# A two-layer decoder step: sample rows first, retention states by heads, mixed rows over the spent input, pages from the first macro on

## The chip, the cores and the metric

The kernel runs on 1 core of one Trainium2 chip. The metric is the device time of one execution in microseconds (us), the median of several runs. One execution was also traced; it has a time of its own.

## The reference, cut to what matters

512 prompt tokens and 8 sample tokens (one per sequence, each with 4096 tokens of past) go through two layers with shared weights. All is float32. The first layer is the one that the change is about:

```python
def even_mixer(h, pos, s0, k_past, v_past, w_in, w_out, ...):
    proj = h @ w_in                                   # 1024 -> 4608 columns
    rq, rk, rv, rg, dq, dk, dv = jnp.split(proj, EVEN_SPLITS, axis=-1)
    rq = rope(rq, pos); rk = rope(rk, pos)            # 4 heads of 128
    ro, s_fin = retention(rq, rk, rv, s0)             # state S = gamma S + k^T v, o = q S
    ro = head_group_norm(ro) * silu(rg)
    dq = rope(rms_norm(dq, qg), pos); dk = rope(rms_norm(dk, kg), pos)
    do = diff_attn(dq, [k_past, dk], [v_past, dv], ...)   # (softmax(q1 k1) - lam softmax(q2 k2)) v
    do = rms_norm(do, sub_g) * (1.0 - lam_init)
    return concat([ro, do]) @ w_out, s_fin, dk, dv
```

For samples, `k_past` and `v_past` are pages of 128 tokens, found by a page table: 8 sequences x 32 pages of keys and as many of values, 256 KB each. The retention state of a sample is 4 heads x 128 x 256 numbers; it is read, updated and written back (4.2 MB each way for the 8 samples). After the mixer comes a squared-ReLU MLP, then a second layer (a gated MLP over chunks of 128 tokens, and another MLP).

## The kernel before, in words

Every product is made of three: each operand is split into a rounded high part and the rest (`xg_hi`, `xg_lo`, `w_hi`, `w_lo`), and high x high, high x low and low x high are added. Weights arrive in chunks of 512 KB into `raw`; ScalarE rounds them (`hi`, L481), the rest is subtracted by `lo` (L488), on POOL for chunks 3 to 12 and on VectorE otherwise (`LO_SWITCH`).

**Input projection.** 18 macros of 256 columns (macros 0 to 5: the queries, keys and values of the attention; 6 to 9: queries and keys of the retention; then value and gate of each retention head in turn). Each macro has five tiles: t = 0 to 3 are 128 prompt tokens each, t = 4 is the 8 sample rows. `natural` (L1441 to L1455) multiplies a tile, two PSUM banks take turns, ScalarE copies a tile out (`evacuate`, L744 to L789).

**The written order.** `plan()` fills `AFTER[m, t]`: which further steps stand behind tile (m, t). All engines run through the same list, each with its part of a step, so an engine that waits in a step holds back all that stands behind it on that engine, PE's next tile too. The steps:

- `rope` (macros 0 to 3) norms and rotates a macro's five tiles on VectorE (L1064 to L1087), with a square and a root on ScalarE (L797, L799); `rot` does it for macros 6 to 9; `turn` transposes the result.
- `kv_step(j)`: two key pages. POOL multiplies a page by the query that `qb` has spread over the partitions (L633), VectorE adds up (L1138). A sequence's softmax runs in `soft1`, `maxT`, `maxB`, `soft2`, `soft3`; `LAG` steps later PE multiplies with the value pages, four at a time (L1495), then `pvO` and `pvT`. There are 8 page buffers of keys and 8 of values; SP loads a page when a buffer's last use is counted (`keys_in`, `values_in`). The last four of each lie over `xT`, which is kept in DRAM meanwhile (`x_kept`). Steps start behind macro 3, one per tile up to macro 4, two per tile from macro 5. Those that are left stand behind the last tile.
- `dA`, `dE`, `dT`, `dB`: one attention unit (128 queries of a head) as scores (L1540), exponentials (L844), mixing and transposes (L1185, L1549), and product with values (L1556); 16 units, one per tile from macro 6; `dnorm` norms the rows.
- `rA`, `rB`, `rS`, `rC`: retention of one head, 128 tokens at a time, under the tiles of macros 11 to 17.
- `sx` and `st`: only behind the last tile. SP loads the samples' states (L566) over the spent `xg`; per sample PE makes the new term (L1519), VectorE updates the state (L1149), PE multiplies it with the queries (L1527).

`qb`, `snew`, `dB`, `rB`, `maxT`, `maxB` and `pvT` all write the one PSUM bank `OUT`; each waits until its last content was read (`OUT_FILL`).

**Behind the list** come the norm of the samples' retention outputs (L1241 to L1258), twelve blocks of mixed rows, each four transposes on PE (L1422), a copy on ScalarE (L913) and a subtraction on VectorE (L1279, L1281), then the samples' columns, and only then the output projection (`wide`, L1639 to L1641, all later phases use it too).

## Time and profile before

| | us |
|---|---|
| median of 3 runs | 2041.03 (2038.61 to 2042.01) |
| the profiled execution | 2045.41 |
| its span, first to last instruction | 2043.6 |
| PE busy | 1882.8 (92%) |
| VectorE (DVE) busy | 909.9 (45%) |
| POOL busy | 636.0 (31%) |
| ScalarE (ACT) busy | 568.6 (28%) |

Times in the trace count from the first instruction. A busy PE is not PE at its peak, since products are pipelined and their ends are modelled. The granted clock is given as a share of full speed. Idle time of an engine that others do not wait for costs nothing, so the table above says little; the stages below say more.

### The profile page before, as it was taken

What the parts mean: (1) busy time and instruction counts of PE and PEld (TensorE: products, weight loads), DVE (VectorE), ACT (ScalarE), POOL (GpSimd) and SP (SyncE); (2) the same over time, 40 slices, a digit from 0 to 9 for tenths busy, and PEclk for the clock granted to TensorE, in tenths of its full rate; (3) what the DMA queues carried; (4) which work ended last, traced back from release to release, by engine and by line L of the source; (5) the groups of instructions that cost most, each with busy time, mean ns of one, the idle gap of its engine ahead of it and who ended that gap; (6) DMA issues with size and microseconds to landing.
All of it is one profiled execution on the core that took longest, in us unless ns stands there. A gap on an engine that the chain in (4) does not pass through costs nothing.

```text
span 2043.6 us, 35465 instructions
## 1 busy us (share of the span) xinstructions
PE 1882.8 (92%) x14237; PEld 1683.9 (82%) x14237; DVE 909.9 (45%) x1155; ACT 568.6 (28%) x915; POOL 636.0 (31%) x510
## 2 busy tenths in 40 slices
PE   4967888899998799999999999979999999999998
PEld 4855555555554599999999899879999999999997
DVE  2577676665552544332333423393323443323331
ACT  4422333322231232221222232303313333212221
POOL 1388554777740013300431100023304224102400
PEclk8988898999996799999999999979999999999999
DMA  6258686899997223332323322202322232332221
GB/s 206 92 165 270 232 258 207 315 335 356 337 320 243 94 83 94 99 92 90 92 93 93 95 63 82 67 10 74 101 86 92 89 98 83 104 91 86 92 93 63
DMA packets 218268, 287.95 MB, mean 141 GB/s; under 512 B 12977, under 2 KB 149762, under 8 KB 217858
## 3 DMA queue, kind: packets, MB, share of 16 engines
q1 hardware_dynamic: 215306, 281.95, 41.8%
q10 hardware_dynamic: 2208, 2.75, 0.4%
q0 software_dynamic: 624, 1.44, 0.4%
q8 instruction: 90, 1.47, 0.3%
q14 instruction: 40, 0.33, 0.0%
HBM read 274.89 MB, written 11.21 MB: 140 GB/s over the span
## 4 chain that ended last, share of the span: by engine, by line
PE 81%; DVE 8%; DMA 3%; ACT 3%; SPq 2%; issue 2%; POOL 1%; ACTq 0%; DVEq 0%
PE ps L1639 18%; PE ps L1641 18%; PE ps L1640 18%; PE ps L1449 6%; PE ps L1451 5%; PE ps L1450 5%; PE ps L1495 4%; DMA vbuf<-in_cache_v 2%; DVE Sc L1138 1%; PE ps L1540 1%; POOL kbuf L633 1%; PE ps L1706 1%; PE ps L1422 1%; PE ps L1527 1%; PE ps L1519 1%
## 5 line engine op out<-in xcount | busy, mean ns | idle before, releaser
L488 DVE TENSOR_TENSOR w_lo<-raw,w_hi 128x1024 fp32r<-128x1024 f32 x238 | 334.7, 1414 | 498.2 <-ACT w_hi L481 497.1
L1639 PE MATMUL ps<-xg_hi,w_hi 128*128 128x260 f32 x1408 | 398.6, 283 | 0.5 <-DVE sTs L1409 0.5
L1641 PE MATMUL ps<-xg_hi,w_lo 128*128 128x260 f32 x1408 | 398.4, 283 | 0.0
L1640 PE MATMUL ps<-xg_lo,w_hi 128*128 128x260 f32 x1408 | 397.3, 282 | 0.0
L633 POOL TENSOR_TENSOR kbuf<-kbuf,Qb 128x512 f32<-128x512 f32 x256 | 344.4, 1373 | 141.0 <-DMA kbuf<-in_cache_k 140.9
L481 ACT ACTIVATE w_hi<-raw 128x1024 fp32r<-128x1024 f32 x248 | 259.1, 1054 | 460.9 <-PE ps L1641 413.0
L1449 PE MATMUL ps<-w_hi,xg_hi 128*128 128x256 f32 (+1 forms) x1200 | 352.4, 294 | 21.8 <-DVE w_lo L488 9.4
L1450 PE MATMUL ps<-w_lo,xg_hi 128*128 128x256 f32 (+1 forms) x1200 | 344.6, 287 | 0.0
L1451 PE MATMUL ps<-w_hi,xg_lo 128*128 128x256 f32 (+1 forms) x1200 | 344.2, 287 | 0.0
L1641 PE MATMUL ps<-h_hi,w_lo 128*128 128x260 f32 x1024 | 289.3, 283 | 0.0
L1639 PE MATMUL ps<-h_hi,w_hi 128*128 128x260 f32 x1024 | 289.1, 282 | 0.0
L1640 PE MATMUL ps<-h_lo,w_hi 128*128 128x260 f32 x1024 | 288.3, 282 | 0.0
L1639 PEld LDWEIGHTS ps<-xg_hi,w_hi 128*128 128x128 f32 x1408 | 265.7, 189 | 0.6 <-DVE sTs L1409 0.5
L1641 PEld LDWEIGHTS ps<-xg_hi,w_lo 128*128 128x128 f32 x1408 | 265.7, 189 | 0.0
L1640 PEld LDWEIGHTS ps<-xg_lo,w_hi 128*128 128x128 f32 x1408 | 265.5, 189 | 0.1
L1449 PEld LDWEIGHTS ps<-w_hi,xg_hi 128*128 128x128 f32 (+1 forms) x1200 | 210.3, 175 | 59.3 <-issue 41.8
L1450 PEld LDWEIGHTS ps<-w_lo,xg_hi 128*128 128x128 f32 (+1 forms) x1200 | 210.5, 175 | 7.0
L1451 PEld LDWEIGHTS ps<-w_hi,xg_lo 128*128 128x128 f32 (+1 forms) x1200 | 210.1, 175 | 7.4
L1641 PEld LDWEIGHTS ps<-h_hi,w_lo 128*128 128x128 f32 x1024 | 192.7, 188 | 0.0
L1639 PEld LDWEIGHTS ps<-h_hi,w_hi 128*128 128x128 f32 x1024 | 192.7, 188 | 0.0
L1640 PEld LDWEIGHTS ps<-h_lo,w_hi 128*128 128x128 f32 x1024 | 192.5, 188 | 0.0
L665 POOL TENSOR_TENSOR tmp<-tmp 128x520 f32<-128x520 f32 x64 | 66.2, 1056 | 405.6 <-DVE tmp L1343 405.6
(274 smaller groups left out, 2543.0 us busy)
## 6 DMA issues: line engine op xcount, KB each, us to landing
kbuf<-in_cache_k SPq DMA_DIRECT2D x256, 256.0 KB, 4.5
vbuf<-in_cache_v SPq DMA_DIRECT2D x256, 256.0 KB, 4.9
raw<-in_w_ffn_up SPq DMA_DIRECT2D x64, 512.0 KB, 3.8
raw<-in_w_ffn_down SPq DMA_DIRECT2D x64, 512.0 KB, 3.5
raw<-in_w_in_odd SPq DMA_DIRECT2D x48, 512.0 KB, 3.8
raw<-in_w_in_even SPq DMA_DIRECT2D x36, 512.0 KB, 5.5
raw<-in_w_out_odd SPq DMA_DIRECT2D x24, 512.0 KB, 3.6
raw<-in_w_out_even SPq DMA_DIRECT2D x12, 512.0 KB, 3.6
```

Source lines behind the costliest of these rows:

```text
L481: act.activation(w_hi[:, c.slot], raw[:, c.slot % 2], ACT.Copy).then_inc(hi_made, 1)
L488: dve.tensor_tensor(w_lo[:, c.slot], raw[:, c.slot % 2], w_hi[:, c.slot].bitcast(F32), ALU.subtract).then_inc(lo_made, 1)
L633: pool.tensor_tensor(kk, kk, Qb[:, s % 2, :], ALU.mult).then_inc(k_weighed, 1)
L665: pool.tensor_tensor(tmp2[:, b, :], tmp1[:, b, :], tmp1[:, b, :], ALU.mult).then_inc(mid_made, 1)
L1138: dve.tensor_reduce(Sc[:, s % SC_SLOTS, g, :], kbuf[i % K_SLOTS][:, :].rearrange("p (b c) -> p b c", c=DH), AXX, ALU.add).then_inc(k_score ...
L1449: pe.matmul(out, xh, wh, start=kk == 0, stop=False, skip_group_check=True)
L1450: pe.matmul(out, xh, wl, start=False, stop=False, skip_group_check=True)
L1451: mm = pe.matmul(out, xl, wh, start=False, stop=kk == KD - 1, skip_group_check=True)
L1495: pe.matmul(ps[row:row + NS, PV[s % 2], :], Sc[:, s % SC_SLOTS, n, :], vbuf[i % V_SLOTS][:, :], start=n < QUAD, stop=n >= NPAGES - QUAD, s ...
L1639: pe.matmul(out, wh, xh, start=kk == 0, stop=False, skip_group_check=True)
L1640: pe.matmul(out, wh, xl, start=False, stop=False, skip_group_check=True)
L1641: mm_ = pe.matmul(out, wl, xh, start=False, stop=kk == KC * groups - 1, skip_group_check=True)
```

## The change

Sample tiles come before the prompt tiles of their macro, those of macros 0 and 1 before all others, with their own rotation (`ropeS`); their weight chunks are loaded ahead of x, two of them into a buffer `early`. All `lo` splits are on VectorE. The list is over 90 tiles in a row; page steps begin with the fifth tile, one per tile up to macro 3, two from macro 4 on; `LAG` is 22 steps in place of 20, and all steps are placed under tiles. The softmax steps stand some steps later within a sequence. Attention units stand on two of three tiles. States are taken head by head under macros 12 to 17: `sL` loads a head's states of all 8 samples in four transfers, `sM` masks the keys, `sU` updates two samples in one bank fill, `sO` multiplies; ScalarE issues the stores. Mixed rows go to `ma_hi`, `ma_lo` over the spent `xg` and to `mb_hi`, `mb_lo`, and their blocks start behind the last tile. The first output macro is multiplied for the first 260 tokens (prompt rows only), then for the others. Normed inputs of later phases get tiles `xb_hi`, `xb_lo`, `h_hi`, `g_hi` and the gate's rows move over the spent `xg`. The reload of `xT` is split in two. Below is the core of the diff; of `plan()` it shows the new lines alone, `FIRST_STEP` is 4, and the two `sU` and `sO` pieces are VectorE's and PE's.

```diff
-LAG = SPS + 4
+LAG = SPS + 6
...
+    seq = [(0, NT), (1, NT)]
+    for m in range(N_IN):
+        seq += [(m, NT)] * (m > 1) + [(m, t) for t in range(NT)]
+    return seq
...
-    if s < NS and at == SPS - 1:
-        out.append(("soft1", s))
-    if 1 <= s < NS - 1 and at == 4:
+    if 1 <= s <= NS and 2 <= at < 7:
+        out.append((("soft1", "maxT", "maxB", "soft2", "soft3")[at - 2], s - 1))
+    if 1 <= s < NS - 1 and at == 8:
         out.append(("qb", s + 1))
-    if 1 <= s <= NS and at < 4:
-        out.append((("maxT", "maxB", "soft2", "soft3")[at], s - 1))
...
+    slots = NTILE + 40
+    first, middle, late = ([[] for _ in range(slots)] for _ in range(3))
+    first[AT[1, NT]].append(("ropeS", 0))
+    for i in range(2):
+        first[AT[0, 1]].append(("qb", i))
+    first[AT[3, NT]].append(("ropeS", 1))
+    first[AT[3, 1]].append(("snew",))
     for m in ROPED:
+        first[read_of(m)].append(("rope" if m < 4 else "rot", m))
+        for hh in range(2):
+            first[read_of(m) + 5 + hh].append(("turn", m, hh))
+    for i in range(len(UNITS)):
+        j = AT[6, NT] + 3 * i // 2
+        middle[j].append(("dA", i))
+        first[j + 1].append(("dE", i))
+        first[j + 2].insert(0, ("dT", i))
+        late[j + 2].append(("dB", i))
+    j = AT[6, NT] + 3 * len(UNITS) // 2 + 2
+    for q in range(NT):
+        first[j + q].append(("dnorm", q))
+    first[AT[11, 1]].append(("sx",))
     for h in range(H):
+        j = AT[11 + 2 * h, NT]
         for n in range(NT):
+            first[j + 6 + n].append(("rC", h, n))
+        first[j + 5].insert(0, ("rS", h))
+        for n in range(NT):
+            first[j + 1 + n].append(("rB", h, n))
+            first[j + n].append(("rA", h, n))
+        j = AT[12, NT] + 8 * h
+        first[j - 1].append(("sL", h))
+        first[j - 1].append(("sM", h))
+        for p in range(NS // 2):
+            first[j + p].append(("sU", h, p))
+        first[j + NS // 2].append(("sO", h))
+    first[NTILE].append(("so1",))
+    first[NTILE + 1].append(("so2",))
+    first[NTILE + 2].append(("soT",))
+    for b in range(12):
+        first[NTILE + b // 2 + 2 * (b > 5)].append(("mix", b))
+    after = [[] for _ in range(slots)]
     step = 0
+    for j in range(slots):
+        n = (j >= FIRST_STEP) + (j >= AT[4, NT])
+        now = []
+        for _ in range(n):
             if step < STEPS:
+                now.append(kv_step(step))
                 step += 1
+                if step == NS * SPS + 7:
+                    now[-1] = now[-1] + [("fz",)]
+        after[j] = first[j] + (now[0] if now else []) + middle[j] + [s for step_ in now[1:] for s in step_] + late[j]
+    assert step == STEPS
...
+            for c in range(2):
                 in_chunk(c)
-
+            sp.dma_start(xst[:, :, 0:D // 2], x_rows[:, :, 0:D // 2]).then_inc(x_loaded, 16)
+            for c in range(2, 4):
+                sp.dma_start(early[:, c - 2], chunk_rows(w_in_even[0], c % 2, IN_COLS[c // 2])).then_inc(early_loaded[c - 2], 16)
+            sp.dma_start(xst[:, :, D // 2:D], x_rows[:, :, D // 2:D]).then_inc(x_rest, 16)
+            sp.wait_ge(pt_loaded, 16)
+            keys_in(0, LOW_SLOTS)
+            in_chunk(AHEAD + 1)
             sp.wait_ge(pro_copied, 10)
             sp.dma_start(x_kept, xT[:, :, :]).then_inc(x_saved, 16)
-            sp.wait_ge(pt_loaded, 16)
-            keys_in(0, LOW_SLOTS)
+            values_in(0, QUAD)
             sp.wait_ge(xg_lo_made, KD)
+            sp.wait_ge(xs_made, 1)
...
+                    if step[0] == "sL":
+                        h = step[1]
+                        if h:
+                            sp.wait_ge(s0_stored, 16 * NS // 2 * h)
+                            sp.wait_ge(out_ready, OUT_FILL["sO", h - 1] + 1)
+                        else:
+                            sp.wait_ge(d_done, NT)
+                        for p in range(NS // 2):
+                            sp.dma_start(s0[p][:, :, :], state_ret[0, 2 * p:2 * p + 2, h].rearrange("s d e -> d s e")
+                                         ).then_inc(s0_loaded[p], 16)
...
+            sp.wait_ge(k_scored, NG)
+            sp.dma_start(xT[:, 0:3, :], x_kept[:, 0:3, :]).then_inc(x_back, 16)
             sp.wait_ge(v_used, NG)
-            sp.wait_ge(k_scored, NG)
-            sp.dma_start(xT[:, :, :], x_kept).then_inc(x_back, 16)
+            sp.dma_start(xT[:, 3:KD, :], x_kept[:, 3:KD, :]).then_inc(x_back, 16)
...
+                elif kind == "sU":
+                    dve.wait_ge(out_ready, OUT_FILL[step] + 1)
+                    dve.wait_ge(s0_loaded[step[2]], 16 * (i + 1))
+                    old = s0[step[2]][:, :, :].rearrange("p s e -> p (s e)")
+                    dve.scalar_tensor_tensor(old, old, GAMMA[i], ps[:, OUT, :], ALU.mult, ALU.add).then_inc(out_read, 1)
+                elif kind == "sO":
+                    dve.wait_ge(out_ready, OUT_FILL[step] + 1)
+                    dve.tensor_copy(sro[:, DVR * i:DVR * i + DVR], ps[0:NS, OUT, 0:DVR]).then_inc(out_read, 1)
...
+                elif kind == "sU":
+                    h, p = step[1:]
+                    pe.wait_ge(k_masked, h + 1)
+                    pe.wait_ge(nat_read, AT[10 + 2 * h, NT] + 1)
+                    wait(pe, out_read, OUT_FILL[step])
+                    for n in range(2):
+                        last = pe.matmul(ps[:, OUT, DVR * n:DVR * n + DVR], kmask[:, 2 * p + n, :], srv[:, DVR * h:DVR * h + DVR],
+                                         start=True, stop=True, skip_group_check=True)
+                    last.then_inc(out_ready, 1)
+                elif kind == "sO":
+                    pe.wait_ge(s_placed, 1)
+                    wait(pe, out_read, OUT_FILL[step])
+                    for s in range(NS):
+                        last = pe.matmul(ps[0:NS, OUT, 0:DVR], qTm[:, i, NS * s:NS * s + NS], s0[s // 2][:, s % 2, :],
+                                         start=s == 0, stop=s == NS - 1)
...
+                elif kind == "mix":
+                    n = MIX.index(i)
+                    pe.wait_ge(r_state, NT * H)
+                    if i < 8:
+                        pe.wait_ge(r_done, NT * (i // 2 + 1))
+                    else:
+                        pe.wait_ge(d_done, NT)
+                    wait(pe, mix_lo, n - 1)
+                    for t in range(NT):
+                        src = ro[:, t, P * i:P * i + P] if i < 8 else doN[:, t, P * (i - 8):P * (i - 8) + P]
+                        last = turn(ps[:, PAIR[n % 2], P * t:P * t + P], src, P)
+                    last.then_inc(mix_ready, 1)
...
+            def prompt_first(c0, groups, high, low):
+
+                pe.wait_ge(nat_read, NTILE)
+                pe.wait_ge(o_copied, NS - 1)
+                pe.wait_ge(mix_lo, 12)
+                for hf in range(2):
+                    if hf:
+                        pe.wait_ge(out_read, len(OUT_FILL))
+                        pe.wait_ge(mix_lo, 13)
+                    for g in range(groups):
+                        c = Chunk(c0, 0, 0, g)
+                        pe.wait_ge(lo_made, c.n + 1)
+                        for blk in range(2):
+                            for k in range(KC):
+                                last = block(c, blk, hf, 0, KC * g + k, k, KC * groups - 1, high, low)
+                        if hf:
+                            last.then_inc(chunk_multiplied, 1)
+                        elif g == 0:
+                            sample_squares()
```

## Rows read from the trace of the kernel before

**Rows 1.** Stages: busy us (count) of PE, PEld, DVE, ACT, POOL; clock, DMA share, GB/s.

```profile
0.00:41.00 41.00, 14.86 (x89) 14.23 (x89) 12.42 (x23) 22.58 (x37) 4.34 (x12) 0.88 0.60 182
41.00:173.00 132.00, 99.75 (x738) 90.07 (x739) 83.19 (x86) 39.58 (x67) 84.53 (x51) 0.87 0.48 160
173.00:402.00 229.00, 191.65 (x1110) 121.59 (x1109) 160.75 (x226) 76.40 (x220) 137.91 (x103) 0.91 0.75 254
402.00:622.00 220.00, 205.71 (x1269) 127.73 (x1268) 125.64 (x226) 62.89 (x115) 146.99 (x114) 0.98 0.94 333
622.00:704.00 82.00, 62.35 (x247) 32.52 (x245) 35.06 (x91) 14.14 (x30) 0.00 (x0) 0.71 0.53 181
704.00:2043.00 1339.00, 1308.48 (x10790) 1297.74 (x10790) 492.82 (x504) 353.05 (x451) 262.19 (x232) 0.98 0.27 85
```

**Rows 2.** Timeline of ACT: a weight chunk awaited; first copies of macros 0, 6, 11.

```profile
31.34 1.06 ACT L481 ACTIVATE w_hi<-raw 128x1024 fp32r<-128x1024 f32 x1 [4.19 <-DMA raw<-in_w_in_even]
...
41.10 0.82 ACT L789 ACTIVATE stg<-ps,small 128x256 f32<-128x256 f32 x2
...
173.07 0.61 ACT L786 ACTIVATE stg<-ps,small 128x128 f32<-128x128 f32 x2
...
401.75 0.47 ACT L789 ACTIVATE sg<-ps,small 128x256 f32<-128x256 f32 x1 [2.67 <-PE ps L1451]
```

**Rows 3.** Timeline of POOL: the first key pages.

```profile
93.97 2.54 POOL L633 TENSOR_TENSOR kbuf<-kbuf,Qb 128x512 f32<-128x512 f32 x2
```

**Rows 4.** Chain of waits, 600 to 740 us: start, us, what.

```profile
622.10 0.45 PE ps L1581 x2
...
635.47 7.47 DMA vbuf<-in_cache_v
...
671.12 1.92 PE ps L1519 x8
673.04 1.82 PE ps L1527 x8
...
676.79 3.56 PE ps L1527 x16
...
704.04 0.56 PE ps L1639
```

**Rows 5.** Timeline of DVE: first and last row of two rope steps.

```profile
71.07 1.49 DVE L1071 TENSOR_REDUCE tiny<-swp 128x20 f32<-128x1280 f32 x1 [4.03 <-ACT swp L797]
...
81.47 0.28 DVE L1087 COPY smp<-stg 8x256 f32<-8x256 f32 x1
...
119.74 1.48 DVE L1071 TENSOR_REDUCE tiny<-swp 128x20 f32<-128x1280 f32 x1
...
134.92 1.24 DVE L1087 COPY smp<-stg 8x256 f32<-8x256 f32 x1
```

**Rows 6.** Groups by line, DVE, 402 to 622 us: busy us, mean ns, idle before.

```profile
L1138 DVE TENSOR_REDUCE Sc<-kbuf 128x8 f32<-128x512 f32 x116 | 73.5, 677 | 17.5 <-POOL kbuf L633 17.4
L488 DVE TENSOR_TENSOR w_lo<-raw,w_hi 128x1024 fp32r<-128x1024 f32 x13 | 19.4, 1495 | 27.9 <-ACT w_hi L481 27.9
```

**Rows 7.** DMA, 400 to 600 us: all packets; issues, KB each, us to landing.

```profile
DMA packets 40444, 68.17 MB, mean 341 GB/s; under 512 B 3985, under 2 KB 10530, under 8 KB 40425
...
vbuf<-in_cache_v SPq DMA_DIRECT2D x121, 256.0 KB, 5.5
```

**Rows 8.** Groups by line, PE, 173 to 402 us: busy us, mean ns, idle before.

```profile
L1540 PE MATMUL ps<-kT,qT 64*128 64x128 f32 (+3 forms) x64 | 28.2, 523 | 10.2 <-ACT pq L844 10.1
...
L1422 PE MATMUL ps<-cst,pq 128*128 128x128 f32 x40 | 7.2, 278 | 8.4 <-ACT rqT L804 5.0 <-DVE pq L1185 3.4
```

**Rows 9.** Waits, 400 to 600 us: us in total, times, longest us.

```profile
PEld ps L1485 <- DVE tiny L1164: 7.3, 4, 3.2
```

**Rows 10.** Busy time by stage, as in rows 1, the end of the states.

```profile
650.00:700.00 50.00, 40.19 (x168) 21.65 (x167) 24.41 (x63) 6.88 (x13) 0.00 (x0) 0.77 0.37 127
```

648 lines of the change are left out of this document (322 added, 326 removed).

## The prediction

> **What bounds the kernel now.** I read the stage table first [rows 1], cut where the traced copies show macros begin: macro 0 is copied out from 41.10 us, macro 6 from 173.07, macro 11 from 401.75 [rows 2]. In it the reader sees four different kernels. From 704 to the end PE is busy 1308 of 1339 us: the change moves buffers there (mixed rows and hidden rows over the spent input, new operands at other addresses) but no instruction, so I leave that stage as it is. From 402 to 622 two resources are near full at once: the DMA share is 0.94 at 333 GB/s and PE is busy 206 of 220 us. From 173 to 402 neither is: PE 192 of 229 us, DMA 0.75. From 41 to 173 DMA stands at 0.48, and the first page is weighed by POOL only at 93.97 [rows 3].
>
> Then the chain of waits across the end of the input projection [rows 4]: its last product ends at 622.5, and the first product of the output projection starts at 704.04. These 81.5 us hold the state loads, the last value pages (a DMA of 7.47 us on the chain), the state products, and from 680.35 on the sample statistics and the mixed rows. PE's granted clock is 0.71 there [rows 1]. Everything the change can win lies before 704, so the question is when that product now starts.
>
> **The change part by part.** I count four stretches, each by what is slowest in it.
>
> *1. To the start of macro 6 (before: 173).* The sample tiles of macros 0 and 1 now go first. Two pairs of weight chunks, 2.1 MB, go ahead of the second half of x: at the 182 GB/s of the first stage [rows 1] that is up to 11.5 us later, but ScalarE had waited 4.19 us for weights there [rows 2], and I take 4 of it: first copy at 45 instead of 41.1. A rotation of the samples' queries follows. It is 512 columns where the rope step that ran without POOL's page work took 81.75 - 71.07 = 10.7 us on 1280 [rows 5], so 4.3 us; with the two copies before and the query broadcasts after it, the first page is at 55, where it was 93.97 [rows 3]. That is the gain of this part, and it is not kept whole, because VectorE then becomes the slow engine. Its work until macro 6: four rope steps, beside POOL's page work, at (136.16 - 119.74 - 1.24) x 4/5 = 12.1 us each (five tiles become four, the copy of 1.24 us goes) [rows 5], 48; the second sample rotation, with POOL beside it, 6; 72 key reductions at 0.677 us [rows 6], 49; 11 chunk subtractions at 1.495 us [rows 6], 16, which POOL did before up to chunk 12; the small softmax steps, each about a key reduction, 7. Together 126 us: 55 + 126 = 181 without one wait. The rope steps go to ScalarE and back, and from macro 4 on four key and soon four value pages, 2.3 MB with the weights, are due per tile, 6.8 us at 341 GB/s [rows 7]. I add 19 us for this: macro 6 starts at 200, 27 us later than before, but with 72 key and 28 value pages done. Bounds 181 (no wait) and 220 (twice the waits).
>
> *2. Macros 6 to 10 (before: 229 us).* 25 tiles as before, with the same 16 attention units, now on 24 tiles instead of 16, so two units per three tiles. The units hold PE up through ScalarE and VectorE: before their score products it idles 10.2 us, before their transposes 8.4 [rows 8]; of 37 us idle in all [rows 1] I let 24 go, as an attention chain then has half a tile more to finish under another tile's products. 205 us, macro 11 at 405. Bounds: 192, PE's busy time of before, and 229, nothing won.
>
> *3. Macros 11 to 17 (before: 220 us).* Added here: the states. Per sample PE did two products of 1.92 and 1.82 us (for four heads each) [rows 4], so 8 x 3.74 = 30 us; four heads by eight samples is the same number now. Their transfers are 4.2 MB in and 4.2 MB out. Taken away: pages. From macro 11 only 84 key and 128 value pages are left after 172 and 128 of each, about 40 fewer than before, 10.5 MB. So the DMA load stays where it was and PE becomes the limit: 206 + 30 = 236 us. The VectorE side of the states, 16 updates of 512 columns, lies beside PE, as VectorE was busy only 126 of 220 us [rows 1]. The last tile ends at 641. SP gets new waits: the loads of a head wait for the attention rows or for the stores of the head before, and pages and weights are queued behind them. Those stores are three tiles old by then, so I cost this at nothing; if it holds, each of four heads is late by a page's landing, 5.5 us [rows 7], 22 us, which the upper bound takes in. ScalarE issues the 16 stores, beside its copies: nothing. Bounds 220 (state products fit in PE's waits for pages) and 250 (30 us on top of the old time).
>
> *4. From the last tile to the output projection (before: 81.5 us).* State loads, state products and the last pages are gone. Left are the statistics, twelve mixed blocks and head 3's last gating. Before, the stretch from the last state product (680.35) to 704.04 held the same statistics and blocks, 23.7 us [rows 4]. The sample's own closing steps leave the path (the first half of the tokens holds prompt rows only, and its products cover them), the gating comes in. I take 25, bounds 20 and 30. The reload of x is now two transfers, the first issued earlier; it is needed only when the first output macro has been multiplied. I cost it at nothing, under that cover; without it it would be 2.1 MB, 6 us at the rate of [rows 7].
>
> **Sum.** 200 + 205 + 236 + 25 = 666 against 704: 38 us less. The profiled execution took 2045.41 us, its span 2043.6; 2045.4 - 38 = 2007.4. The median of the runs is 2041.03, 4.4 below the profiled execution, so the prediction is 2003.
>
> **A rule weighed.** The states now travel in 32 transfers of 256 KB, where they were 16 of 512 KB. The pages are 256 KB each, and with many in flight the queue moved 341 GB/s over 200 us [rows 7]; so the states' 8.4 MB cost 25 us of transfer, already in step 3. The Trainium skill, "DMA: Bandwidth & Descriptors", section "Bandwidth", says to batch transfers to at least 1 MiB and gives 138 GB/s at 64 KB and 341 at 1 MB; an estimate by its lower figure would make the states 61 us instead of 25, and the total 2039. The trace does not agree with that for 256 KB pages side by side.
>
> **Rivals.**
>
> *The stage packs to its busy time.* Stretches 2 and 3 fall to the lower bounds of PE, 192 and 226 (some of the 30 us in waits for pages), and the end to 20: 28 us less, 1975. For it: early pages let the transfers run without gaps, and DMA is at 0.75 in stretch 2 [rows 1]. Against: the same chain through three engines in order.
>
> *The one output bank stalls PE (the other side).* State updates (16) and state outputs (4) fill the same single PSUM bank that rotations, attention, maxima and retention outputs use, and each fill must wait until the last was read. A VectorE read stands in its queue behind key reductions that wait for pages. The row nearest: PE waited up to 3.2 us for such a small VectorE step, four times [rows 9]. At 3.2 us on 20 fills it is 64 us, more than the 38 won: 2067. It decides from 1.9 us per fill. Against: the waits of that row average 1.8, and the state steps stand before their tile's key reductions.
>
> *Nothing won in the attention stretch and waits doubled early.* 229 instead of 205 and 212 instead of 200: 36 us back, 2039, about no change. For it: VectorE is loaded in both, and rope steps beside POOL take 16.4 instead of 10.7 us [rows 5].
>
> *State transfers run as they did before the change,* thinly: 127 GB/s from 650 to 700, where they had the queue almost alone [rows 10]. Then 8.4 MB take 66 instead of 25 us: 2044. Against: there they alternated with products that they waited for.
>
> **Chances.** The forecast 0.52; packed 0.21; bank stall 0.13; nothing won 0.10; thin state transfers 0.04. A measurement of this kernel can tell about 0.2%, 4 us, from no change. Faster: 0.52 + 0.21 + half of "nothing won" 0.05 = 0.78. Same 0.05. Slower: bank and thin transfers, 0.17. With all bounds together the sum would run from 1951 (614 instead of 666) to 2066 (729); not all fall on one side, so the range goes from 1972, the packed case, to 2045, which takes in the two cases near no change and leaves out most of the bank stall. The forecast's own range is 1988 to 2020.
>
> **What would show it.** Right: first POOL page near 55 us; macro 6 near 200 and macro 11 near 405; state products between the tiles of macros 12 to 17 with PE busier than 0.94; the first output product near 666 at the end of some 25 us of mixed blocks; 1339 us after it. Wrong in step 1 if VectorE is not the engine that the early tiles wait for; in step 2 if macros 6 to 10 still take 229; in step 3 if PE idles before state products or retention outputs until a VectorE read (bank stall), or if value pages are still the wait; in step 4 if the output projection waits for x, weights or the samples. The whole is wrong if the stage after the first output product changes by over 5 us.

## The result, and the profile after

The changed kernel is slower: 2060.66 us (median of six runs, 2055.66 to 2067.02) against 2041.52 us (six runs, 2038.53 to 2045.26), a ratio of 1.0094 with a 95% interval of 1.0071 to 1.0118. The forecast was 2003. The profiled execution took 2062.81 us, its span 2061.0.

Stages of the changed kernel, cut where its own macros begin; columns as in [rows 1]:

```profile
0.00:40.00 40.00, 13.89 (x89) 11.64 (x89) 14.09 (x27) 24.14 (x41) 4.32 (x12) 0.97 0.86 264
40.00:204.00 164.00, 122.29 (x798) 99.30 (x798) 117.43 (x145) 40.03 (x73) 102.93 (x74) 0.85 0.59 201
204.00:445.00 241.00, 194.69 (x1116) 129.66 (x1116) 149.60 (x215) 65.97 (x195) 141.26 (x105) 0.86 0.73 245
445.00:697.00 252.00, 226.16 (x1391) 147.15 (x1389) 121.64 (x227) 75.92 (x143) 104.19 (x78) 0.95 0.81 276
697.00:722.00 25.00, 11.80 (x59) 9.15 (x58) 16.83 (x38) 12.03 (x22) 0.00 (x0) 0.63 0.27 106
722.00:2061.00 1339.00, 1307.84 (x10792) 1298.04 (x10791) 494.34 (x510) 353.44 (x453) 262.11 (x232) 0.98 0.28 85
```

The cuts come from the timeline of ScalarE, as in [rows 2]: first copies of macros 0, 6 and 11.

```profile
39.93 0.81 ACT L845 ACTIVATE smp<-ps,small 8x256 f32<-8x256 f32 x2
...
203.87 0.61 ACT L842 ACTIVATE stg<-ps,small 8x128 f32<-8x128 f32 x2 [6.55 <-PE ps L1543]
...
444.94 0.47 ACT L845 ACTIVATE srg<-ps,small 8x256 f32<-8x256 f32 x1
```

The timeline of POOL, as in [rows 3], shows the first key pages at 50.1 us, where they were at 93.97:

```profile
50.09 9.98 POOL L685 TENSOR_TENSOR kbuf<-kbuf,Qb 128x512 f32<-128x512 f32 x8 [44.86 <-ACT Qb L876]
```

And the chain of waits from the last retention product of the input projection to the first product of the output projection, as in [rows 4] (start, us, what):

```profile
696.39 0.43 PE ps L1689 x2
696.82 0.45 PE ps L1691 x2
...
699.87 1.31 DVE tiny L1250 x4
701.21 0.38 DVE tiny L1253 x4
...
704.66 1.05 DVE sro L1260 x3
705.73 1.22 DVE sro L1263
707.00 2.93 PE ps L1513 x16
...
721.74 0.56 PE ps L1720
```

L1250 to L1263 are the closing steps of the samples' own retention rows (`so1`, `so2`).

Against the kernel before, the start of macro 6 came 31 us later (204 for 173), macros 6 to 10 took 12 us more (241 for 229), macros 11 to 17 took 32 us more (252 for 220), and the tail 57 us less (25 for 82). 31 + 12 + 32 - 57 is 18, the 17.4 us between the spans. The last stage is 1339 us in both.

Where PE waited in macros 6 to 10 (waits, 204 to 445 us: total, times, longest):

```profile
DVE tiny L1316 <- ACT pq L906: 37.7, 12, 5.0
DVE tiny L1311 <- PE ps L1652: 32.6, 12, 7.2
...
PE ps L1513 <- DVE tiny L1292: 16.5, 3, 7.9
...
PE ps L1513 <- DVE pq L1318: 10.8, 2, 6.5
...
PE ps L1650 <- ACT pq L906: 4.1, 4, 1.8
```

L1513 behind L1292 is the transpose of a sample's row maxima (maxT), behind L1318 that of a unit's mixed maps (dT); L1650 are the unit's scores (dA). VectorE itself waited 70 us for the units: for their exponentials (L1316) and for their scores (L1311). In the kernel before, 173 to 402 us, the same wait at the maxima and the same wait of VectorE for scores were smaller:

```profile
PE ps L1422 <- DVE tiny L1159: 8.6, 2, 5.5
...
DVE tiny L1178 <- PE ps L1542: 4.4, 5, 2.3
```

### The profile page after: what moved, and what is told of

Same layout as the page of the kernel before. It is cut to its first block, busy times and chain, and to the rows that moved or that the text cites. A ratio compares the mean times of both kernels' runs of the same rounds, so it can differ in the third digit from the quotient of the medians.

```text
span 2061.0 us, 35524 instructions
## 1 busy us (share of the span) xinstructions
PE 1876.7 (91%) x14237; PEld 1694.9 (82%) x14237; DVE 913.9 (44%) x1160; ACT 571.5 (28%) x923; POOL 614.8 (30%) x500
## 4 chain that ended last, share of the span: by engine, by line
PE 81%; DVE 9%; ACT 3%; DMA 3%; issue 2%; SPq 1%; POOL 0%; ACTq 0%; DVEq 0%
PE ps L1720 18%; PE ps L1721 18%; PE ps L1722 18%; PE ps L1541 6%; PE ps L1543 6%; PE ps L1542 6%; PE ps L1587 3%; DMA vbuf<-in_cache_v 2%; DVE Sc L1230 2%; PE ps L1650 1%; PE ps L1513 1%; PE ps L1835 1%; PE ps L1610 1%; DVE w_lo L533 1%; DVE tb L1490 1%
## 5 line engine op out<-in xcount | busy, mean ns | idle before, releaser
L1720 PE MATMUL ps<-xb_hi,w_hi 128*128 128x260 f32 x1408 | 399.5, 284 | 0.5 <-DVE sTs L1500 0.5
L1721 PE MATMUL ps<-xb_lo,w_hi 128*128 128x260 f32 x1408 | 398.9, 283 | 0.0
L1722 PE MATMUL ps<-xb_hi,w_lo 128*128 128x260 f32 x1408 | 398.8, 283 | 0.0
L1720 PEld LDWEIGHTS ps<-xb_hi,w_hi 128*128 128x128 f32 x1408 | 266.3, 189 | 0.6 <-DVE sTs L1500 0.5
L1722 PEld LDWEIGHTS ps<-xb_hi,w_lo 128*128 128x128 f32 x1408 | 266.6, 189 | 0.0
L1721 PEld LDWEIGHTS ps<-xb_lo,w_hi 128*128 128x128 f32 x1408 | 266.3, 189 | 0.1
L1542 PE MATMUL ps<-w_lo,xg_hi 128*128 128x256 f32 (+1 forms) x720 | 214.3, 298 | 0.0
L1543 PE MATMUL ps<-w_hi,xg_lo 128*128 128x256 f32 (+1 forms) x720 | 213.4, 296 | 0.0
L1230 DVE TENSOR_REDUCE Sc<-kbuf 128x8 f32<-128x512 f32 x256 | 161.5, 674 | 27.2 <-POOL kbuf L685 27.0
L1541 PE MATMUL ps<-w_hi,xb_hi 128*128 128x256 f32 (+1 forms) x480 | 135.4, 282 | 4.1 <-DVE xb_lo L1410 4.1
```

What stands on the lines that cost most here:

```text
L1230: dve.tensor_reduce(Sc[:, s % SC_SLOTS, g, :], kbuf[i % K_SLOTS][:, :].rearrange("p (b c) -> p b c", c=DH), AXX, ALU.add).then_inc(k_score ...
L1541: pe.matmul(out, xh, wh, start=kk == 0, stop=False, skip_group_check=True)
L1542: pe.matmul(out, xh, wl, start=False, stop=False, skip_group_check=True)
L1543: mm = pe.matmul(out, xl, wh, start=False, stop=kk == KD - 1, skip_group_check=True)
L1720: pe.matmul(out, wh, xh, start=kk == 0, stop=False, skip_group_check=True)
L1721: pe.matmul(out, wh, xl, start=False, stop=False, skip_group_check=True)
```

## The experiments

Ratios are to the kernel before, measured beside each run. The stretches are those of one profiled execution each; executions of the changed kernel spread over some 11 us, so a few us in a stretch say little alone. Macro 6's start counts from 0. The times are rounded one by one; differences in the text are taken before rounding.

| kernel | median us | ratio, 95% interval | macro 6 at | macros 6-10 | macros 11-17 |
|---|---|---|---|---|---|
| before | 2041.5 | 1 | 173 | 229 | 220 |
| the change | 2060.7 | 1.0094, 1.0071 to 1.0118 | 204 | 241 | 252 |
| e1 thin pages | 2038.8 | 0.9996, 0.9975 to 1.0016 | 197 | 233 | 243 |
| e2 units in each tile | 2054.2 | 1.0068, 1.0042 to 1.0094 | 199 | 245 | 245 |
| e3 no states | 2023.0 | 0.9919, 0.9891 to 0.9948 | 198 | 240 | 216 |
| e4 maxima a tile earlier | 2052.3 | 1.0068, 1.0042 to 1.0093 | 200 | 232 | 252 |
| e5 mix behind keys | 2057.2 | 1.0110, 1.0083 to 1.0136 | 200 | 227 | 255 |
| e6 rotations apart | 2060.5 | 1.0106, 1.0081 to 1.0130 | 202 | 240 | 252 |
| e7 states' own bank | 2056.1 | 1.0092, 1.0074 to 1.0110 | 199 | 244 | 249 |
| e8 three moves | 2050.0 | 1.0074, 1.0050 to 1.0099 | 198 | 235 | 248 |
| e9 no pages in 6-10 | 2102.2 | 1.0299, 1.0273 to 1.0325 | 199 | 174 | 272 |
| e10 no attention | 1992.2 | 0.9760, 0.9733 to 0.9787 | 202 | 182 | 240 |
| e11 scores first | 2076.4 | 1.0181, 1.0154 to 1.0208 | 199 | 252 | 257 |
| e12 together | 2083.0 | 1.0196, 1.0168 to 1.0225 | 200 | 278 | 241 |
| e13 thin weighing | 2015.4 | 0.9893, 0.9861 to 0.9926 | 184 | 214 | 255 |
| e14 thin reductions | 2031.0 | 0.9964, 0.9945 to 0.9983 | 191 | 235 | 253 |
| e15 short chain | 2029.9 | 0.9942, 0.9914 to 0.9969 | 202 | 210 | 252 |
| e16 the same, each tile | 2028.3 | 0.9942, 0.9907 to 0.9976 | 196 | 220 | 244 |
| e17 chunks later | 2039.2 | 0.9998, 0.9979 to 1.0018 | 197 | 230 | 248 |
| e18 and own bank | 2030.3 | 0.9945, 0.9924 to 0.9966 | 199 | 228 | 236 |

### Which of the suspects is it

**e1, thin pages.**

```diff
-            eng.dma_start(dst, cache[0][bass.ds(pg, 1)].rearrange("a t h d -> (a t) (h d)")).then_inc(done, 16)
+            eng.dma_start(dst[:, 0:w], cache[0][bass.ds(pg, 1)].rearrange("a t h d -> (a t) (h d)")[:, 0:w]).then_inc(done, 16)
```

The callers give `w` as 512 for the first eight pages of each kind and as 64 from there.

> The changed kernel (2060.7 us), but from the ninth key page and the ninth value page on only 64 of a page's 512 columns are transferred; the rest of the buffer keeps what it held, so the samples' attention is computed from other data. Every instruction, transfer and wait stays; only the bytes go (126 of 134 MB of pages lose seven eighths). Theory 'pages': macros 6 to 10 (241 us) and 11 to 17 (252 us) are set by the supply of pages, eight a tile, through the lock-step of loads and uses; without the bytes they fall near PE's own busy time, about 200 and 230, and macros 0 to 5 (164) by some 10: total about 1985. Theory 'chain': they are set by PE, ScalarE and VectorE handing short steps to each other in order (in macros 6 to 10, 45 of 57 us of PE's gaps end at maxima, rotations of weights and attention products, 4 at value pages); then macros 6 to 10 stay at 220 or more, macros 11 to 17 lose the 14 us of gaps before value products: total 2025 or more.

Macros 6 to 10 took 233 us with the pages' bytes almost gone. The stages of this run, 197 to 430 and 430 to 673:

```profile
197.00:430.00 233.00, 187.91 (x1117) 129.55 (x1117) 149.52 (x216) 66.01 (x195) 141.99 (x105) 0.84 0.22 57
430.00:673.00 243.00, 216.54 (x1386) 148.75 (x1385) 120.82 (x226) 75.19 (x142) 105.90 (x78) 0.92 0.34 95
```

At 57 instead of 245 GB/s the gaps of PE are as long as in the change (233 - 188 = 45 us). Transfers do not set macros 6 to 10; the theory "pages" falls there, and keeps 8 us in macros 11 to 17.

**e2, units in each tile.**

```diff
-        j = AT[6, NT] + 3 * i // 2
+        j = AT[6, NT] + i
...
-    j = AT[6, NT] + 3 * len(UNITS) // 2 + 2
+    j = AT[6, NT] + len(UNITS) + 2
```

The last two lines take the row normalisations (`dnorm`) along: the change has them in macro 11, this run in macros 6 to 10, as the kernel before.

> The changed kernel, with the 16 attention units one per tile from the first tile of macro 6 (as before the change) in place of two per three tiles; the row normalisations follow two tiles after the last unit as now. The prediction's step 2 took it that spreading them lets 24 of 37 us of PE's idle time go; if that is right, undoing it costs some 10 to 20 us: 2070 to 2080. If spreading is what made macros 6 to 10 slower (241 against 229: the last, widest units now meet the rotations of macros 8 and 9 and softmax steps of two more samples), it wins about 10: 2050. If pages set the pace, it changes under 4 us.

Macros 6 to 10 stayed (245 for 241), though VectorE waited only 5.1 us for scores there, where it was 32.6. How far the units stand apart is worth nothing in the stretch in which I had priced it at 24 us. Macros 11 to 17 lost 7 us. One place where the normalisations had cost something shows in the waits of macro 11: a query broadcast of PE (L1564) waited 4.4 us for ScalarE's copy of a retention output in the change, and 0.8 us here. Whether the rest of the 7 us is theirs is not known.

**e3, no states.** The final waits on the states' stores go too.

```diff
-        first[j - 1].append(("sL", h))
-        first[j - 1].append(("sM", h))
-        for p in range(NS // 2):
-            first[j + p].append(("sU", h, p))
-        first[j + NS // 2].append(("sO", h))
...
+                    dve.memset(sro[:, :], 0.0)
```

> The changed kernel without the samples' retention states: their loads, masks, products, updates, outputs and stores are left out, and the samples' retention rows are zeros (ret_state_sample is not written). The prediction priced them at 30 us of PE in macros 11 to 17 and nothing else: 2031. If the single output bank and SP's new waits cost on top of that (theory 'states'), 40 to 55 us go and macros 11 to 17 fall to 210 or less: 2005 to 2020. If PE waits for pages there anyway and the products fill such gaps, 10 us go: 2050.

The stage of macros 11 to 17 in this run:

```profile
438.00:653.00 215.00, 199.47 (x1255) 128.46 (x1255) 107.30 (x204) 75.35 (x142) 103.50 (x78) 0.97 0.83 284
```

36 us went, of which 226.2 - 199.5 = 27 are PE's busy time and 9 are waits. Without states the stretch still takes 216 us, 10 more than the 206 that I had as its base.

**e4, maxima a tile earlier.**

```diff
-    if 1 <= s <= NS and 2 <= at < 7:
-        out.append((("soft1", "maxT", "maxB", "soft2", "soft3")[at - 2], s - 1))
+    if 1 <= s <= NS and at in (1, 3, 4, 5, 6):
+        out.append(({1: "soft1", 3: "maxT", 4: "maxB", 5: "soft2", 6: "soft3"}[at], s - 1))
```

> The changed kernel, with one step moved: the reduction of a sample's scores to its row maxima (VectorE, soft1) stands one page step, and so one tile, earlier, so that it is no longer in the same tile as the transpose (PE, maxT) that waits for it; before the change they were a tile apart too. Theory 'chain': that transpose ended 16.9 us of PE's gaps in macros 6 to 10 and 3.8 later; three quarters of it go, some 12 to 15 us: 2047. Rival: VectorE is simply late there because its key reductions wait for pages, and PE waits for its next result instead: under 4 us, 2058 to 2062.

Macros 6 to 10 fell by 9 us in these two executions; by all executions the gain is not clear of noise, as the intervals of e4 and the change overlap. PE's wait at the transpose, 16.5 us in the change, is no longer among its waits, but those of this run, 200 to 432 us, show its successor, an attention product that waits for the output bank until VectorE has read the maxima:

```profile
PE ps L1666 <- DVE tiny L1295: 15.8, 2, 9.9
```

VectorE is as late as before; another instruction of PE meets it.

### Moves in VectorE's queue

**e5, mix behind keys**, and **e6, rotations apart**:

```diff
 e5
-        first[j + 1].append(("dE", i))
+        middle[j + 1].insert(0, ("dE", i))
 e6
-        first[read_of(m)].append(("rope" if m < 4 else "rot", m))
+        first[read_of(m) + {6: 1, 7: 2, 9: 1}.get(m, 0)].append(("rope" if m < 4 else "rot", m))
```

> The changed kernel, with one step moved within its tile: the mixing of a unit's two softmax maps (dE: two exponentials on ScalarE, three small steps on VectorE) stands behind the tile's first page step in place of ahead of it. In macros 6 to 10 of the changed kernel VectorE waited 37.7 us, 12 times, for those exponentials, with the tile's four key reductions (0.6 us each) queued behind. Theory 'VectorE's queue' (VectorE runs 5 to 16 us behind PE there because it waits in order, and PE then waits for it): two reductions move into each wait, 16 x 1.2 us, and about half shows: macros 6 to 10 fall by 8 to 12, total 2050. Rival: what PE needs next is the mix, and it now comes 1.2 us later, 16 times: 2062 to 2075.

> The changed kernel, with three of the four rotations of retention queries and keys (rot on VectorE, some 8 us each) moved one or two tiles later, into tiles in which VectorE has no mix of an attention unit to make (macro 6's by one tile, macro 7's by two, macro 9's by one; macro 8's stands in such a tile already). In the changed kernel VectorE's lag behind PE jumps from 6 to 12 and 16 us where a rotation stands ahead of a mix, and the transposes of mixed maps ended 10.8 us of PE's gaps. Theory 'VectorE's queue': those gaps go, 8 to 12 us: 2050. Rival: the rotation's 8 us delay the next tile's mix by as much: within 4 us of 2061.

Neither moved the time: both intervals hold the change's 1.0094. (e5's profiled execution is the fastest of its four, so its 227 us are not typical.) In e6 the transposes of mixed maps no longer wait, which had been 10.8 us, but the scores wait more than the 4.1 us of the change. From the waits of e6, 203 to 443 us:

```profile
PE ps L1650 <- ACT pq L906: 13.6, 6, 4.4
```

**e7, the states' own bank.** PE's fill is shown; VectorE's read follows it, with two semaphores of its own for these fills.

```diff
-                    wait(pe, out_read, OUT_FILL[step])
+                    own = h < 3
+                    if own:
+                        pe.wait_ge(s_placed, 1)
+                        wait(pe, su_read, NS // 2 * h + p)
+                    else:
+                        wait(pe, out_read, OUT_FILL[step])
                     for n in range(2):
-                        last = pe.matmul(ps[:, OUT, DVR * n:DVR * n + DVR], kmask[:, 2 * p + n, :], srv[:, DVR * h:DVR * h + DVR],
+                        last = pe.matmul(ps[:, TURN if own else OUT, DVR * n:DVR * n + DVR], kmask[:, 2 * p + n, :], srv[:, DVR * h:DVR * h + DVR],
```

> The changed kernel, with 12 of the 16 state updates (heads 0 to 2) filled into the bank of the transposes, which stands idle from macro 11 on, in place of the single output bank; all products, transfers and reads stay. Leaving the states out took 36 us from macros 11 to 17 where the products were priced at 30. If the shared bank costs the rest (gaps of 6.0 us before query broadcasts and 3.2 before state products end at a read of that bank), 5 to 10 us go: 2052 to 2056. If the price is PE's products themselves and their weights, under 3 us: 2058 to 2062.

Nothing to be seen at this place: 1.0092. e18 asks again.

**e8, three moves** (e4, e5 and e6 together).

> The changed kernel with three moves together: the maxima a tile earlier (alone 8.6 us less in macros 6 to 10), the mix behind the first page step and the rotations apart. If each removes a wait of its own the macros 6 to 10 fall by 8.6 + 8 + 8, to about 215, and the total to 2036. If they all draw on the same lag of VectorE, about 12 go: 2048. Rival: the first wait removed is replaced by the next in line on the output bank (attention outputs waiting for the maxima's read): no better than the maxima alone, 2052.

1.0074, no better than e4 alone, as the rival had it: waits that were removed were replaced, as seen in e4 and e6.

### Taking one side away

**e9, no pages in macros 6 to 10**, and **e10, no attention**:

```diff
 e9
-        n = (j >= FIRST_STEP) + (j >= AT[4, NT])
+        n = 0 if AT[6, NT] <= j < AT[11, NT] else (j >= FIRST_STEP) + (j >= AT[4, NT])
 e10
-        middle[j].append(("dA", i))
-        first[j + 1].append(("dE", i))
-        first[j + 2].insert(0, ("dT", i))
-        late[j + 2].append(("dB", i))
+        pass
...
```

In e10 the engines' own parts of these steps and the waits for them go too, and the prompt's attention rows are zeros.

> The changed kernel, with no page step (key pages, softmax steps, value pages, query broadcasts) in macros 6 to 10; they follow from macro 11 on, two per tile, and the last 47 of 153 run behind the last tile. The total is slower (those steps alone take 24 tiles of pages at about 6 us, 2150 to 2200) and says nothing; macros 6 to 10 do. PE's busy time there is 195 us with 28 us of value products and broadcasts, so 165 without. Theory 'VectorE's queue' (PE waits because the units' short steps stand behind key reductions and maxima): with these gone the gaps fall from 46 to 15 or less, macros 6 to 10 take 175 to 185. Rival 'the unit's own chain' (scores, maxima, exponentials, mix, transposes, products pass through three engines in order, pages or not): the 46 us stay, 205 to 215.

> The changed kernel without the prompt's attention units: scores, maxima, exponentials, mixes, transposes and products are left out, and the prompt's attention rows are zeros. Rotations, pages and softmax steps of the samples stay. By busy times alone PE loses some 50 to 60 of 195 us in macros 6 to 10. If pages are what is next, 25 tiles at 2.5 MB and 341 GB/s are 184 us: macros 6 to 10 at 185 to 195, total about 2010. If neither the units nor the pages alone set the pace but VectorE's queue does (rotations and maxima ahead of key reductions), 200 to 215. Rival: PE-bound, 25 tiles at the 5.7 us of macro 16, 145 to 160, total 1970.

Macros 6 to 10 without pages (e9), then without attention (e10):

```profile
199.50:373.10 173.60, 145.15 (x874) 115.53 (x875) 58.61 (x100) 58.89 (x174) 5.05 (x5) 0.88 0.13 40
```

```profile
201.60:383.80 182.20, 153.09 (x868) 86.73 (x869) 126.18 (x151) 35.05 (x83) 141.20 (x102) 0.94 0.92 322
```

Units alone take 174 us. Pages alone take 182, with the DMA engines busy for 0.92 of the time, at 322 GB/s. Both together take 241. So neither alone is slow; the 59 us above the longer of the two come from what they share. PE's own time is a part of that: it is busy 195 us with both, 13 more than the 182. The rest are waits. The groups by line of VectorE show one such thing. First the changed kernel, 204 to 445 us, then e9:

```profile
L1230 DVE TENSOR_REDUCE Sc<-kbuf 128x8 f32<-128x512 f32 x99 | 62.1, 674 | 0.6 <-POOL kbuf L685 0.6
...
L1318 DVE SCALAR_TENSOR_TENSOR pq<-pq,tiny 128x128 f32<-128x128 f32 (+3 forms) x16 | 14.8, 922 | 0.6
...
L1195 DVE TENSOR_TENSOR stg<-stg,cst 128x1280 f32<-128x1280 f32 x4 | 8.8, 2211 | 0.1
```

```profile
L1318 DVE SCALAR_TENSOR_TENSOR pq<-pq,tiny 128x128 f32<-128x128 f32 (+3 forms) x16 | 8.8, 552 | 0.6
L1195 DVE TENSOR_TENSOR stg<-stg,cst 128x1280 f32<-128x1280 f32 x4 | 6.0, 1491 | 0.1
```

The mix of a unit takes 922 ns beside POOL's page work and 552 without it, the wide step of a rotation 2211 and 1491. The kernel before paid this price too, as its own group, 173 to 402 us, shows; so it makes the stretch long in both kernels and is not what the change added:

```profile
L1185 DVE SCALAR_TENSOR_TENSOR pq<-pq,tiny 128x128 f32<-128x128 f32 (+3 forms) x16 | 17.7, 1106 | 0.6
```

**e11, scores first**, and **e12, together** (e11 with e2 and e4):

```diff
-        after[j] = first[j] + (now[0] if now else []) + middle[j] + [s for step_ in now[1:] for s in step_] + late[j]
+        after[j] = first[j] + middle[j] + [s for step_ in now for s in step_] + late[j]
```

> The changed kernel, with one step moved within its tile: a unit's scores and their maxima (dA) stand ahead of both page steps of the tile in place of between them. In macros 6 to 10 of the changed kernel VectorE waited 32.6 us at those maxima for PE's scores (4.4 us before the change), with two key reductions queued behind each, and PE made the scores behind the tile's value products. Theory 'VectorE's queue': the wait shrinks to a few us and VectorE's lag with it, macros 6 to 10 fall by 10 to 15, total 2047. Rival: VectorE waits as long at the exponentials instead (37.7 us there now): within 4 us of 2061.

> The changed kernel with three moves together: one unit per tile, the samples' maxima a tile earlier, scores ahead of the page steps. Alone the first two gave 6.4 and 8.4 us less in the medians. If each removes a wait of its own and the third gives 10 to 15, the total is 2033, faster than the kernel before (2040). If they draw on the same lag, 2043 to 2048.

Both came out slower, on the side of neither expectation, and with that my theory of VectorE's queue fell in its simple form. The waits of e11, 200 to 450 us, point to the reason:

```profile
DVE tiny L1316 <- ACT pq L906: 49.1, 12, 7.2
...
DVE tiny L1311 <- PE ps L1652: 28.4, 12, 6.2
...
PE ps L1650 <- ACT pq L906: 18.0, 8, 3.1
```

PE's scores now waited 18 us for the exponentials of the unit before (4.1 us in the change), because those use the same two banks and are made only in the tile after their scores, behind the copy of that tile's products. That points at the unit's chain: scores in tile j, exponentials and mix in j + 1, transposes and products in j + 2.

### The three causes apart

**e13, thin weighing**, and **e14, thin reductions**:

```diff
 e13
-                        pool.tensor_tensor(kk, kk, Qb[:, s % 2, :], ALU.mult)
+                        pool.tensor_tensor(kk[:, 0:64], kk[:, 0:64], Qb[:, s % 2, 0:64], ALU.mult)
 e14
-   kbuf[i % K_SLOTS][:, :].rearrange("p (b c) -> p b c", c=DH),
+   kbuf[i % K_SLOTS][:, :].rearrange("p (b c) -> p b c", c=DH)[:, :, 0:8],
```

> The changed kernel, but POOL weighs only 64 of the 512 columns of every key page (the samples' scores are wrong in the other columns); transfers, VectorE's reductions and all waits stay. If (a) VectorE's loss beside POOL is what the two share: its steps go back to the durations without pages (mix 550 ns, the wide rotation step 1490), some 25 us of its 150 in macros 6 to 10, and macros 6 to 10 fall to 215 to 225; the rope steps of macros 0 to 5 gain too, 164 to about 150; total about 2020. If order and waits decide: macros 6 to 10 stay above 233, total above 2045.

> The changed kernel, but VectorE's key reductions sum 8 of each 64 columns (the samples' scores are partial sums); POOL's weighing, transfers and all waits stay. A reduction of 674 ns should take some 150 to 200. If (b) the reductions ahead of VectorE's other steps are what the two share: 50 of VectorE's 150 us in macros 6 to 10 go and macros 6 to 10 fall to 210 to 220. If not, they stay above 233; macros 0 to 5 gain up to 15 in both cases.

e13 came as theory (a) said: macro 6 started at 184, macros 6 to 10 took 214 us, and VectorE's groups, 184 to 398 us, were back at their durations without pages:

```profile
L1230 DVE TENSOR_REDUCE Sc<-kbuf 128x8 f32<-128x512 f32 x99 | 62.1, 675 | 0.0
...
L1318 DVE SCALAR_TENSOR_TENSOR pq<-pq,tiny 128x128 f32<-128x128 f32 (+3 forms) x16 | 9.0, 564 | 0.6
L1195 DVE TENSOR_TENSOR stg<-stg,cst 128x1280 f32<-128x1280 f32 x4 | 6.0, 1494 | 0.1
```

Macro 6's start is best held against all the runs that leave the early part as it is (196 to 204): it came 12 to 20 us earlier. e13 also has POOL done sooner, but VectorE's waits for POOL had been only 0.6 us in macros 6 to 10, while its own busy time fell from 150 to 124 us; so the gain there most likely lies in VectorE's own steps.

e14 is inconclusive in macros 6 to 10. They took 235 us although VectorE's busy time fell further than in e13, from 150 to 108 us, but this is the slowest of its eight executions. The ratio to before is 1.3% lower than the change's (some 27 us), and which stretch the typical execution gains in is not known. So (b) is neither shown nor excluded.

**e15, short chain** (with e4), and **e16, the same with a unit in each tile** (with e2):

```diff
-        first[j + 1].append(("dE", i))
-        first[j + 2].insert(0, ("dT", i))
-        late[j + 2].append(("dB", i))
+        late[j].insert(0, ("dE", i))
+        middle[j + 1].append(("dT", i))
+        late[j + 1].append(("dB", i))
```

> The changed kernel, with the samples' maxima a tile earlier, and a unit's chain a tile shorter: the exponentials and the mix (dE) stand at the end of the tile of its scores in place of in the next one (where ScalarE made them only when that tile's products were done), the transposes (dT) behind the next tile's first page step and the products (dB) at its end. If (c) the chain's length is what holds PE: the waits at the scores (9 us), at the transposes (11) and at the maxima (17) mostly go, macros 6 to 10 fall to 215 to 225, total 2035 to 2045, no slower than the kernel before. Rival: VectorE then waits for the exponentials at the end of the tile with the next tile's reductions behind it, and the waits only change places: 2052 (as the earlier maxima alone) or slower.

> As the run before, with one unit in every tile in place of two in three. If the shorter chain frees PE, units may stand closer: macros 6 to 10 as there, macros 11 to 17 up to 7 us less (as one unit per tile alone gave): 2030 to 2040. Rival: with a unit in every tile VectorE has no tile to catch up in, and the 16 tiles take over 12 us each: 2060 or slower.

Both are faster than the kernel before, and macros 6 to 10 of e15 took 210 us. The stage, and PE's groups that had idled there:

```profile
202.00:412.00 210.00, 187.12 (x1118) 119.10 (x1118) 146.30 (x215) 67.91 (x195) 137.25 (x102) 0.93 0.83 279
```

```profile
L1650 PE MATMUL ps<-kT,qT 64*128 64x128 f32 (+3 forms) x64 | 28.2, 523 | 0.0
...
L1513 PE MATMUL ps<-cst,pq 128*128 128x128 f32 x40 | 8.1, 302 | 2.4 <-DVE pq L1318 2.4
```

Scores wait for nothing any more, transposes 2.4 us where it was 10.8. VectorE is as busy as in the change and waits longer for scores (48.8 us, 12 times, against 32.6); it is PE that no longer waits for it. e15 differs from e4 in these three lines alone, and the ratio goes from 1.0068 to 0.9942, with intervals far apart: the chain's length is the cause that the schedule can remove. (The three lines also give each step another place within its tile; e5 and e11, which changed such places alone, won nothing.) A unit in each tile (e16), with its row normalisations back in macros 6 to 10, shifts time from macros 11 to 17 to macros 6 to 10 and adds nothing.

### Macros 11 to 17

**e17, chunks later**, on e16:

```diff
-                if m < N_IN and t == NT - 1:
-                    in_chunk(2 * m + AHEAD + 3)
+                if m > 0 and t == 0 and j <= NTILE:
+                    in_chunk(2 * m + AHEAD + 1)
```

> The run e16 (2028, macros 11 to 17 at 244 us), with SP's load of a macro's second weight chunk two tiles later in SP's order, where the subtraction that frees its buffer is long done; pages that were queued behind that wait go out ahead of it. If SP's wait holds pages back, PE's 11.5 us of gaps before value products shrink by half or more: macros 11 to 17 at 236 to 239, total about 2021. If the value pages are late because they wait for their own buffers (SP waited 20.8 us for used pages too): no change within 3 us, 2026 to 2030. Rival on the other side: the chunk itself now lands too late for ScalarE's copy, 5 to 10 us slower.

A miss. SP's waits, first e16 from 415 to 690 us, then e17 from 420 to 690:

```profile
SPq L570 <- DVE w_lo L533: 46.2, 7, 22.6
SPq L544 <- DVE Sc L1230: 23.3, 13, 5.7
SPq L544 <- PE ps L1587: 20.8, 10, 6.3
```

```profile
SPq L544 <- PE ps L1587: 36.2, 11, 5.7
SPq L570 <- DVE w_lo L533: 31.0, 2, 22.6
```

SP waited 15 us less for subtractions and 15 us more for used value pages: value pages wait for their own buffers. Macros 11 to 17 gained nothing (248 for 244) and macros 6 to 10 took 10 us more; why those did is open. It is not the rival of the late chunk: no wait of ScalarE for a chunk is in the trace from 197 to 675 us.

**e18, and the states' own bank** (e17 with e7).

> The run e17 with the state updates of heads 0 to 2 in the bank of the transposes as well (alone on the changed kernel: 4 to 5 us less in the median, inside the noise). If the single output bank costs anything of the 244 us, another 3 to 6 us go: some 2016. If the states' price is PE's own products: within 2 us of e17.

Here the bank shows: 0.9945 against e17's 0.9998, intervals apart, and macros 11 to 17 at 236 us, 11 less. That is some 0.9 us for each of the 12 fills moved. So on top of e17 the single output bank costs something, which it did not visibly do in the change as it stood (e7). But e18 only comes back to the ratio of e16, from which e17 had lost; what the bank costs in e16 itself was not run.

## Why the prediction was wrong

By the profiled execution the forecast was 2007.4 and 2062.8 came, 55.4 us more. By stretches: 4 + 36 + 16 + 0.

**Step 1, to the start of macro 6: right in the sum, partly by luck.** 204 against 200, inside 181 to 220. The chunks ahead of x cost nothing (first copy at 39.9, not 45), and the first page came at 50.1, not 55. From there VectorE was busy 113 us, where I had added up 126, and 41 us went without work of it, where I had added 19 for waits: the errors cancel. That VectorE is the engine that the early tiles wait for is borne out by e13: with VectorE undisturbed by POOL, macro 6 starts 12 to 20 us earlier.

**Step 2, macros 6 to 10: wrong, and the largest term.** The sentence that failed is "of 37 us idle in all [rows 1] I let 24 go, as an attention chain then has half a tile more to finish under another tile's products". PE idled 46 us: 33 of the 36 us are waits and 3 are busy time. The two rows behind the 24 did not hold them either: 10.2 and 8.4 are 18.6 us, and 5.0 of the 8.4 ended at ScalarE's copy of turned rows and not at a unit's mix [rows 8]. The change spreads the units, but each unit keeps its own distances: exponentials one tile after the scores, transposes two, just as in the kernel before. There was no half tile. e2 shows that the spreading is worth nothing there, e15 what the distances are worth: 23 us against e4, with intervals far apart. With the distances a tile shorter, and soft1 moved, PE idled 23 us. The stretch got 12 us slower, most likely in good part by something that I had passed over as moved only: soft1 and maxT now share a tile, and PE's wait at that transpose went from 8.6 to 16.5 us (e4, which parts them, took 9 us less in its profiled execution, which is not clear of noise). The bounds were wrong as well: 229, "nothing won", could not be the upper end when steps on the same path were moved together.

**Step 3, macros 11 to 17: wrong by 16.** Its two terms were 206 and 30. The states cost 36, of which 27 are PE's busy time (so the 30 was near) and 9 are waits that I had priced at nothing (e3). The base was 216, not 206: I took PE's busy time of before for the time, though without the states PE still idles 16 us. A part of these 10 us may be the row normalisations, which the change moved into macro 11 and which I had priced nowhere: e2 and e16, where they stand in macros 6 to 10 again, took some 7 us less in macros 11 to 17 than the change and e15. SP's new waits cost nothing that a run could show (e17 moved another wait of SP and won nothing); e1 gives 8 us to the pages' bytes.

**Step 4, the tail: right in size, with some luck.** From 696.39 to 721.74 are 25 us, and the reload of x is off the path as said. The sample's closing steps are not: VectorE's part of them (L1250 to L1263) is some 4 us of the chain shown above, ahead of mixed blocks that stand behind them in the same queues, though the first product does not need their rows. I had taken them off the path, so the rest was that much shorter than I thought. The last stage stayed at 1339.

**The rivals.** "Nothing won in the attention stretch" was nearest in mechanism, but its 229 was still too low. "One output bank stalls PE" gave 2067, near the time that came, by a mechanism that did not decide: in the change e7 shows no more than the noise, and e18 some 0.9 us per fill where 1.9 was the point from which it decides. "Packs to its busy time" would need more than e15 does (210 us, where it said 192). The thin state transfers did not come: the states' loads landed in 5.9 us (median) between pages in 5.4, with 276 GB/s moved from 445 to 697. The Trainium skill, "DMA: Bandwidth & Descriptors", section "Bandwidth", asks for batches of at least 1 MiB; the traces do not bear that out for 256 KB transfers side by side, which together with the 512 KB chunks moved 322 GB/s in e10 and 341 in the kernel before [rows 7]. (The lower bounds of the four stretches add up to 613 us and not 614; nothing hangs on it.)

**The clock** followed the waits. In macros 6 to 10 the granted clock was 0.86 in the change, with PE idle 46 of 241 us, and 0.93 in e15, with 23 of 210; the same products were 195 and 187 us of busy time. Of the two levels, 1.2 and 2.4 GHz, the lower one was thus granted for a smaller part of the time where PE waited less, and some 8 of the 31 us between the two come from there.

Not tried: e15 with the states' own bank and the chunks left where they were. By e15 and e18 it may be the best of all, but no run shows it.

## What to carry to other kernels

When work is spread out, check whether the distances inside one unit of it change, or only those between units: in this kernel a chain over three in-order engines cost PE by the tile boundaries it crosses, not by its share of busy time (e15). When a change moves two steps that wait for one another, look whether they end up in the same slot; removing one such wait mostly hands it to the next in line (e4, e8), until the chain itself is shortened (e15). A stage's busy time is a lower bound for its time and not an estimate of it: the idle share that it has now stays unless a named mechanism takes it.

## What was not expected of the hardware

The prediction had counted on POOL's page work slowing the rope steps [rows 5]. What the runs add is which steps it slows: VectorE's steps with two wide operands (mix 922 against 552 ns, rotation step 2211 against 1491), but not its reduction of one operand: 674 ns beside 1.39 us weighings, 675 beside 0.39 us ones (e13). The Trainium skill, "SBUF — State Buffer", section "SBUF: two separate sides", has VectorE contend with POOL for a shared pair of ports in a step with two SBUF inputs (against a POOL operation that reads SBUF) or in a two-port performance mode, and in no others; these rows agree.

A page of an eighth of the columns landed in 1.8 us (median) where a full one took 3.9, yet POOL waited 87.3 us for them in macros 6 to 10 in place of 98.9: most of that wait is not for the bytes but for loads that are issued late.
